# A new map of on-chip memory for an eight-core encoder layer: weight buffers with several terms, and side steps placed anew

**Trace summary.** The page is one execution under the profiler, slowest core; times in us unless marked ns, Lnnn a source line. Parts: engine busy times, 40 slices in busy tenths (PEclk is TensorE's granted clock), DMA queues, the critical chain, the costliest instruction groups (busy, mean ns, idle before and its releaser), DMA issues.

```text
span 946.4 us, 12484 instructions; the slowest of 8 cores (926.3 to 946.4 us)
## 1 busy us (share of the span) xinstructions
PE 859.2 (91%) x4107; PEld 606.9 (64%) x4107; DVE 740.3 (78%) x699; ACT 620.1 (66%) x588; POOL 26.2 (3%) x53
## 2 busy tenths in 40 slices
PE   8999979999999899999999959999987878977987
...
DVE  4536579775769779777899779999887888887886
ACT  4532478645478788665857639978677667666765
...
PEclk9999999999999899999999979999999988989978
DMA  8961299974689999995999989999999999999990
GB/s 233 339 226 45 91 296 326 317 250 170 206 270 337 346 341 328 339 355 204 322 343 337 331 309 321 342 344 336 326 346 344 338 329 348 343 334 334 322 382 26
DMA packets 43502, 278.65 MB, mean 294 GB/s; under 512 B 5356, under 2 KB 5932, under 8 KB 12512
## 3 DMA queue, kind: packets, MB, share of 16 engines
...
HBM read 277.26 MB, written 0.54 MB: 294 GB/s over the span
## 4 chain that ended last, share of the span: by engine, by line
PE 58%; DMA 25%; issue 7%; DVE 5%; ACT 3%; SPq 1%; POOL 1%; ACTq 0%; DVEq 0%; POOLq 0%
PE ps L1247 57%; DMA raw<-w 24%; DVE wlo L830 2%; ACT whi L481 2%; PE ps L1250 2%; DMA x_raw<-xwide 1%; SPq L416 1%; SPq L433 1%; ACT gate_s L481 0%; DVE kT L924 0%; DVE st L1117 0%; DVE k_cv L919 0%; ACT x L666 0%; ACT yT L819 0%; DVE q_cv L879 0%
## 5 line engine op out<-in xcount | busy, mean ns | idle before, releaser
L830 DVE TENSOR_TENSOR wlo<-raw,whi 128x2048 fp32r<-128x2048 f32 (+2 forms) x263 | 564.5, 2172 | 92.4 <-ACT whi L481 90.9
L481 ACT ACTIVATE whi<-raw 128x2048 fp32r<-128x2048 f32 (+2 forms) x263 | 472.7, 1819 | 137.6 <-DMA raw<-w 85.1
L1247 PE MATMUL ps<-whi,x_hi 128*80 128x512 f32 (+1 forms) x224 | 92.7, 414 | 4.3 <-ACT q_tok L481 4.3
L1247 PE MATMUL ps<-whi,x_lo 128*80 128x512 f32 (+1 forms) x224 | 90.5, 404 | 0.0
L1247 PE MATMUL ps<-whi,x1T_hi 128*80 128x512 f32 (+1 forms) x176 | 69.6, 396 | 4.6 <-DVE x1T_lo L830 3.6
L1247 PE MATMUL ps<-whi,x1T_lo 128*80 128x512 f32 (+1 forms) x176 | 69.2, 393 | 0.0
L1247 PE MATMUL ps<-wlo,x_hi 128*80 128x512 f32 (+1 forms) x224 | 61.4, 396 | 0.0
L1247 PE MATMUL ps<-wlo,hT 128*64 128x512 f32 x172 | 48.3, 397 | 13.3 <-DVE wlo L830 13.2
L1247 PE MATMUL ps<-wlo,x_own 128*64 128x512 f32 (+1 forms) x176 | 52.2, 423 | 7.4 <-DVE wlo L830 7.2
L1247 PE MATMUL ps<-whi,x_own 128*128 128x512 f32 (+1 forms) x176 | 56.4, 448 | 0.1
L1247 PE MATMUL ps<-whi,hT 128*128 128x512 f32 (+1 forms) x200 | 56.0, 403 | 0.0
...
## 6 DMA issues: line engine op xcount, KB each, us to landing
...
```

Source lines behind the costliest of these rows:

```text
L481: copy = lambda o, i, **kw: nc.scalar.activation(o, i, ACT.Copy, **kw)
L830: return tt(o, i, high.bitcast(F32), ALU.subtract)
L1247: return nc.tensor.matmul(o, a, b, start=start, stop=stop, skip_group_check=True)
```

**Old kernel.**

- time, median of 3 runs: 944.14 us (943.29 to 961.85)
- profiled execution, its own time: 947.93 us
- span of its slowest core (core 0): 946.4 us (the others 926.3 to 940.0)
- busy: TensorE, VectorE, ScalarE: 859.2 (91%), 740.3 (78%), 620.1 us (66%)
- granted TensorE clock of core 0, mean: 0.953
- DMA: 278.65 MB, mean 294 GB/s
- chain that ended last: TensorE 58%, DMA 25%, issue 7%, VectorE 5%, ScalarE 3%

**Computes.**

```python
def reference(x, w_in, ...):                       # x: 1 x 512 x 2048, float32
    hproj = x @ w_in[l]                            # 2048 -> 3*1024 (attention), 4*1024 (mLSTM q k v o), 16 gates, 2*2048
    na_qkv, ml_q, ml_k, ml_v, ml_o, ml_gates, merge_g = jnp.split(hproj, IN_SPLIT_POINTS, axis=-1)
    y_na = neighborhood_attention(...)             # 16 heads x 64, window 8 x 16 on the 8 x 64 grid
    y_ml = mlstm_branch(...)                       # 4 heads x 256, both directions, conv3 + silu on q and k
    g_na, g_ml = jnp.split(jax.nn.sigmoid(merge_g), 2, axis=-1)
    mixed = g_na * (y_na @ w_branch_na[l]) + g_ml * (y_ml @ w_branch_ml[l])
    x = layer_norm(DEEPNORM_ALPHA * x + mixed @ w_out[l], ln1_g[l], ln1_b[l])
    u = x @ ffn_w_up[l]                            # 2048 -> 2 * 5504
    gate, val = jnp.split(u, 2, axis=-1)
    a = jax.nn.gelu(dwconv_centred(gate, conv_w, conv_b), approximate=False)
    f = (a * val) @ ffn_w_down[l]                  # 5504 -> 2048
    x = layer_norm(DEEPNORM_ALPHA * x + f, ln2_g[l], ln2_b[l])
```

**Patch.** Every tile of on-chip memory gets a new address. A raw buffer can now have several terms: spans of tiles in which it may be used, with other data in its place between them; `ring` picks among them the buffer that is free first. The buffer at 104 is used for tiles 10 to 17 and again from tile 80, those at 112 and 120 from tile 40 and again from tile 106. Counting how far behind the tile that it waits for each tile stands, the DMA may now be ahead by (before / after): 7 / 7 tiles for tiles 8 to 11, 5 / 7 for 12 to 15, 7 / 8 for 18 to 47, 10 / 12 for 54 to 62, 10 / 11 for 63 to 74, 10 / 10 for 75 to 86, 10 / 11 for 87 to 90, 11 or 10 / 12 for 92 to 101, 10 / 13 for 102 to 107, 12 / 14 for 110 to 119, and 12 / 16 from tile 121 to the end. A dictionary `AFTER_FIRST` gives the additional signal that the first DMA of a term waits for. `k_cv` has four buffers in place of two, the second pair for j of 4 and more. Many side steps move, most by half a tile or one tile, in the three tables. The number of `whi` buffers, the distance by which the conversions run ahead, and all arithmetic stay as they were.

```diff
 ACT_AT = {
     ("gate_parts",): 7.5, ("gate_weights",): 5, ("k_centre", 1): 3, ("k_centre", 2): 5, ("k_centre", 5): 9.5,
     ("k_centre", 7): 12.5, ("k_sigmoid", 0): 4, ("k_sigmoid", 2): 6, ("k_sigmoid", 3): 6, ("k_sigmoid", 4): 10,
...
...
-RAW_SLOTS = [(0, 0, 0), (8, 0, 0), (16, 0, 0), (24, 0, 0), (178, 0, 0, 11), (186, 0, 0, 11), (40, 0, 0), (208, 0, 0), (72, 12, T_X_FREE), (80, 12, T_X_FREE),
-             (96, T_MLO + 4, T_MLO), (152, T_MLO + 5, T_MLO), (160, T_MLO + 6, T_MLO, T_BNA + 2), (168, T_BNA, T_MLV),
-             (32, T_OUT + 2, T_BML + 1), (127, T_OUT + 4, T_BML + 1)]
-HI_SLOTS = [(48, 0, 0), (56, 0, 0), (64, 0, 0), (88, 12, T_X_FREE), (104, T_MLO + 4, T_MLO)]
+LAST_MIXED = gate_tile(NCH - 1) - 2
+
+
+RAW_SLOTS = [(40, (0, 0)), (48, (0, 0)), (56, (0, 0)), (64, (0, 0)), (72, (0, 0)), (80, (0, 0)), (88, (0, 0)), (214, (0, 0)),
+             (96, (10, T_X_FREE)), (104, (10, T_X_FREE, 17), (T_MLV, T_MLV - 4)), (136, (T_MLO, T_MLO)), (206, (T_MLO + 2, T_MLO + 2)),
+             (112, (T_MLO, T_MLO, T_MERGE + 3), (T_OUT + 2, T_OUT + 1, LAST_MIXED)),
+             (120, (T_MLO, T_MLO, T_MERGE + 19), (T_OUT + 2, T_OUT + 1, LAST_MIXED)),
+             (178, (T_MLV, T_MLV)), (198, (T_BNA + 5, T_BNA + 1)), (144, (T_BML + 2, T_BML))]
+HI_SLOTS = [(8, (0, 0)), (16, (0, 0)), (24, (0, 0)), (32, (12, T_X_FREE)), (128, (T_MLO + 4, T_MLO))]
+
+
+AFTER_FIRST = {(104, 1): ("s_ps", PAIRS), (206, 0): ("a_done", ML_H), (198, 0): ("ml_y", 1), (112, 1): ("mix_done", 4), (120, 1): ("mix_done", 4)}
 
 
 def ring(slots):
 
     last, count, plan = [None] * len(slots), [0] * len(slots), []
+    entered = set()
     for n in range(NT):
-        free = [k for k, slot in enumerate(slots) if slot[1] <= n <= (slot[3] if len(slot) > 3 else NT)]
-        k = min(free, key=lambda k: slots[k][2] if last[k] is None else last[k] + 1)
-        plan.append((k, count[k], slots[k][2] if last[k] is None else last[k] + 1))
+        free = {}
+        for k, (at, *spans) in enumerate(slots):
+            for turn, (first, since, *until) in enumerate(spans):
+                if first <= n <= (until[0] if until else NT):
+                    free[k] = (since if last[k] is None else max(since, last[k] + 1), turn)
+        k = min(free, key=lambda k: free[k][0])
+        since, turn = free[k]
+        plan.append((k, count[k], since, None if (k, turn) in entered else (slots[k][0], turn)))
+        entered.add((k, turn))
         last[k], count[k] = n, count[k] + 1
     return plan
 
 
-
 X_PIECES = [(0, 1), (1, 1), (2, 1), (3, 1), (4, 2), (6, 2), (8, 4), (12, 4)]
 IN_QUARTERS = (0, 1, NT - 2, NT - 1)
 
 RAW_PLAN, HI_PLAN = ring(RAW_SLOTS), ring(HI_SLOTS)
-X_KEY_FIRST = next(n for n, (_, _, free) in enumerate(RAW_PLAN) if free >= T_X_FREE)
+X_KEY_FIRST = next(n for n, (_, _, free, _) in enumerate(RAW_PLAN) if free >= T_X_FREE)
...
         raw = [sb(f"raw{k}", [P, 4 * COLS], at) for k, (at, *_) in enumerate(RAW_SLOTS)]
         wlo = [sb(f"wlo{k}", [P, 4 * COLS], at, F32R) for k, (at, *_) in enumerate(RAW_SLOTS)]
-        whi = [sb(f"whi{k}", [P, 4 * COLS], at, F32R) for k, (at, _, _) in enumerate(HI_SLOTS)]
-
-        at = [216.0]
+        whi = [sb(f"whi{k}", [P, 4 * COLS], at, F32R) for k, (at, *_) in enumerate(HI_SLOTS)]
+
+        at = [0.0]
...
-        xT_raw = sb("xT_raw", [P, KB, S], 104)
...
-        xT_hi = sb("xT_hi", [P, KB, S], 72, F32R)
...
-        xT_lo = sb("xT_lo", [P, KB, S], 104, F32R)
...
-        xk_raw = sb("xk_raw", [P, KB, KEYS], 96)
...
-        k_cv = [sb(f"k_cv{i}", [P, S], at) for i, at in enumerate((32, 36))]
...
-        g_sig = sb("g_sig", [T, 2 * D], 178)
...
-        mixed = sb("mixed", [T, D], 136)
...
-        x1T_hi = sb("x1T_hi", [P, KB, T], 194, F32R)
...
-        hT = [sb(f"hT{i}", [P, CHUNK, 2 * T_OWN], 190 + 2 * i, F32R) for i in range(2)]
...
+        xT_raw = sb("xT_raw", [P, KB, S], 128)
...
+        xT_hi = sb("xT_hi", [P, KB, S], 96, F32R)
...
+        xT_lo = sb("xT_lo", [P, KB, S], 128, F32R)
...
+        xk_raw = sb("xk_raw", [P, KB, KEYS], 128)
...
+        k_cv = [sb(f"k_cv{i}", [P, S], at) for i, at in enumerate((32, 34, 151.75, 153.75))]
...
+        g_sig = sb("g_sig", [T, 2 * D], 112)
...
+        mixed = sb("mixed", [T, D], 165)
...
+        x1T_hi = sb("x1T_hi", [P, KB, T], 186, F32R)
...
+        hT = [sb(f"hT{i}", [P, CHUNK, 2 * T_OWN], 160 + 2 * i, F32R) for i in range(2)]
...
-        xtok_in = [sem(f"xtok_in{i}") for i in range(len(x_tok))]
+        xtok_in = bias_in + [sem(f"xtok_in{i}") for i in range(4, len(x_tok))]
...
-            for n, (slot, _, free) in enumerate(RAW_PLAN):
+            for n, (slot, _, free, entry) in enumerate(RAW_PLAN):
                 if n in (2, 3):
                     x_piece(4 + n)
...
                     sp.dma_start(xk_raw[:, 4 * piece:4 * piece + 4, :], xkey_d[:, 4 * piece:4 * piece + 4, :]).then_inc(piece_in[piece], 16)
-                if n == next(m for m in range(NT) if RAW_SLOTS[RAW_PLAN[m][0]][0] in (152, 160)):
-                    sp.wait_ge(s["a_done"], ML_H)
+                if entry in AFTER_FIRST:
+                    signal, count = AFTER_FIRST[entry]
+                    sp.wait_ge(s[signal], count)
...
                 if j >= 2:
                     act.wait_ge(s["k_done"], j - 1)
-                nc.scalar.activation(k_cv[j % 2][:, :], ps[:, j, :], ACT.Identity, scale=mlpar[:, 8 + j, 1:2],
+                nc.scalar.activation(k_cv[j % 2 + 2 * (j >= 4)][:, :], ps[:, j, :], ACT.Identity, scale=mlpar[:, 8 + j, 1:2],
                                      bias=mlpar[:, 8 + j, 3:4]).then_inc(s["k_conv_a"], 1)
...
             def xs(k):
-                act.wait_ge(xtok_in[k % len(x_tok)], 16 * (k // len(x_tok) + 1))
+                act.wait_ge(xtok_in[k % len(x_tok)], 16 * (k // len(x_tok) + 1 + 2 * (k % len(x_tok) < 4)))
```

More of the change, by code:

```diff
@@ L84 @@
     ("k_centre", 7): 12.5, ("k_sigmoid", 0): 4, ("k_sigmoid", 2): 6, ("k_sigmoid", 3): 6, ("k_sigmoid", 4): 10,
[L85 to L98, removed]
+    ("k_sigmoid", 6): 13, ("k_sigmoid", 7): 15.5, ("mT", 0): 99, ("mT", 2): 103, ("mT", 3): 105.5, ("merge_gate", 0): 53,
@@ new lines @@
+    ("merge_gate", 2): 60.5, ("merge_gate", 3): 62.5, ("merge_gate", 6): 77, ("merge_gate", 7): 81, ("ml_aT", 0): 28.5,
+    ("ml_aT", 1): 31, ("ml_aT", 2): 38, ("ml_aT", 3): 40.5, ("ml_exp", 0): 23, ("ml_exp", 2): 32.5, ("ml_exp", 3): 35.5,
+    ("ml_norm",): 87.5, ("ml_sum", 0, 0): 24, ("ml_sum", 0, 1): 25, ("ml_sum", 1, 1): 28, ("ml_sum", 2, 0): 33,
+    ("ml_sum", 2, 1): 33.5, ("ml_sum", 3, 0): 35.5, ("ml_sum", 3, 1): 36.5, ("na_exp", 0): 41.5, ("na_exp", 1): 44.5,
+    ("na_exp", 2): 48.5, ("na_exp", 4): 54.5, ("na_exp", 5): 56.5, ("na_exp", 6): 61.5, ("na_pT", 0): 46, ("na_pT", 1): 48.5,
@@ new lines @@
+    ("na_pT", 2): 54, ("na_pT", 4): 60, ("na_pT", 6): 67, ("na_y", 0): 51, ("na_y", 1): 53.5, ("na_y", 2): 57.5,
+    ("na_y", 3): 61.5, ("na_y", 4): 64.5, ("na_y", 5): 66.5, ("na_y", 6): 70.5, ("na_y", 7): 74, ("nk_out", 0): 20.5,
+    ("nk_out", 1): 21.5, ("nk_out", 2): 22.5, ("nk_out", 3): 24, ("nk_out", 4): 27.5, ("nk_out", 5): 30, ("nk_out", 7): 30,
+    ("nq_columns",): 29, ("nq_out", 1): 26.5, ("nv_out", 0): 36, ("nv_out", 1): 39.5, ("o_gate", 1): 46.5, ("q_conv", 0): 16,
+    ("q_conv", 1): 16.5, ("q_out", 0): 13, ("q_out", 1): 14.5, ("q_sigmoid",): 19.5, ("x1_columns", 0): 120.5,
@@ L99 @@
+    ("x1_columns", 1): 120.5, ("x1_columns", 2): 120.5, ("x1_columns", 3): 120.5, ("x80",): 2.5, ("x96", 1): 8.5,
+    ("xk", 0): 10.5, ("xk", 1): 11.5, ("xk", 2): 12.5, ("xs", 0): 74.5, ("xs", 2): 77.5, ("xs", 3): 78.5, ("yml",): 91.5,
 }
 DVE_AT = {
-    ("ax", 1): 79.5, ("ax", 7): 82.5, ("branch_ml", 0): 95.5, ("branch_ml", 1): 98, ("branch_ml", 2): 99.5,
-    ("branch_ml", 3): 102.5, ("branch_na", 0): 90, ("branch_na", 1): 93, ("branch_na", 2): 94.5, ("branch_na", 3): 97.5,
-    ("f_columns",): 10, ("f_tokens",): 12.5, ("k_sides", 1): 3, ("k_sides", 2): 5, ("k_sides", 4): 9.5, ("k_sides", 5): 9.5,
+    ("ax", 1): 79.5, ("ax", 7): 82.5, ("branch_ml", 0): 96, ("branch_ml", 1): 98, ("branch_ml", 2): 99.5,
@@ L104 @@
+    ("branch_ml", 3): 101.5, ("branch_na", 0): 88.5, ("branch_na", 1): 93.5, ("branch_na", 2): 94.5, ("branch_na", 3): 98.5,
+    ("f_columns",): 10.5, ("f_tokens",): 11.5, ("k_sides", 1): 3, ("k_sides", 2): 5, ("k_sides", 4): 9.5, ("k_sides", 5): 9.5,
     ("k_sides", 6): 12, ("k_sides", 7): 13, ("k_silu", 0): 4, ("k_silu", 2): 6, ("k_silu", 3): 6, ("k_silu", 4): 10,
-    ("k_silu", 5): 11, ("k_silu", 6): 13.5, ("k_silu", 7): 15.5, ("mT", 0): 98, ("mT", 1): 101, ("mT", 2): 103, ("mT", 3): 104,
@@ L106 @@
[L106 to L115, removed]
@@ L116 @@
-    ("residual", 3): 117, ("rows",): 8, ("scaled_identity",): 4.5, ("x1_columns", 0): 120.5, ("x1_columns", 1): 121.5,
-    ("x1_columns", 2): 121.5, ("x1_columns", 3): 121.5, ("x80",): 5.5, ("x96", 0): 5.5, ("x96", 1): 8.5, ("xk", 0): 10.5,
-    ("xk", 1): 11.5, ("xk", 2): 12.5, ("xk", 3): 15.5,
```

(136 more changed lines are left out.)

13 lines of the change are left out of this document (8 added, 5 removed).

**Estimate beforehand.** The prediction took the DMA to bound the FFN and TensorE the part before it. From 944.1 us it subtracted 8.7 for banked tiles and 1.5 for the early stretch: about 934 us, range 925 to 943.

**Outcome.** The edit saved 1.4% of the run time.

The changed kernel takes 929.77 us (median of 5 runs, 926.9 to 941.49) against 943.29 us before (5 runs): ratio 0.9864, 95% interval 0.984 to 0.9889. By the ratio that is 12.8 us less (1.36% of 943.29), beside the 10 us that were forecast, inside the range and within 2%. In some executions the cores of a die are granted a lower clock and take longer; the medians here are those of all executions, the ratios and their intervals leave the slow ones out.

What follows compares the result with a forecast made beforehand.

Steps and rivals of the forecast that it cites:

- The bound: In the FFN the DMA, busy all the time at 342 GB/s, sets the end; before the FFN TensorE is the bound.
- a stop counts once, and late ones count: Before the FFN, banking tiles at full buffers counts once, not per tile; only the last DMA stops matter, 12.2 us at most.
- The term of the banked tiles: Last DMA stops before the DMA-bound stretch: greater lead wins about 6 us at 430 to 450 and 2.7 at 560 to 570.
- the stop between 430 and 450 us: Tiles 88 to 98: DMA idle for 9.5 us; lead grows only one or two tiles, winning about 6 us.
- the one between 560 and 570 us: DMA idle for 2.7 us before the DMA-bound stretch; disappears as the FFN lead goes from 12 to 16, winning 2.7 us.
- the side steps (1.5 us): Early convolution stretch, 94.6 to 141.9 us: more lead, `k_cv` buffers and new places may give back 1 to 2 us.
- The way to the other side: Moved attention side steps stop TensorE before tile 88 by 12 us or more; about 947 us, no chance of its own given.

**Why the prediction was right in its sum, and where its terms were off.**

**The main cause.** In the FFN each core's DMA moves 340 GB/s without a gap, so the end is set by how many of the 278.65 MB have landed before. In the changed kernel 168.4 MB have landed by 580 us and before 164.1 (median over the cores): 4.3 MB, at 340 GB/s 12.6 us, where 12.8 us were measured. About half comes from the greater lead (the DMA stopped at full buffers twice, between 420 and 460 us and in the first layer norm, and now hardly stops) and half from the new places of the side steps, which let TensorE come 5.5 us sooner from its first key product (at about 150 us) to its first branch product (291.2 us before, 285.7 after, median over the cores), so that the buffers come free sooner. With the map and the buffers alone the ratio was 0.9919, with the new places of the side steps alone 0.993, with both 0.9864.

**The bound was named rightly.** The prediction held that the FFN is bound by the DMA and that only time in which the DMA stood still earlier can be won. That held. The chain of waits before had 30 us of DMA in every chunk of 37 us. The changed kernel's FFN moves 341 GB/s where 339.5 were moved before (median over the cores, 580 to 860 us). The Trainium skill ("Perfetto Trace Analysis", Roofline) gives 358 GB/s as a core's share of HBM when both cores of a pair read; the median over the cores from 580 to 860 us was 339.5 to 341 GB/s in every kernel timed here, 5% under it, so the trace agrees.

**That a stop counts once, and late ones count, was right.** Closing the two added buffers up to tile 101 brought the first stop back and cost 6.9 us (0.9937 against 0.9864), though all 17 buffers were there in the FFN and TensorE worked as before. Leaving 13 buffers in the FFN brought the stop into the layer norm and cost 6.3 us. So both the lead at tiles 87 to 101 and that of the FFN were needed; one without the other gives about half of the whole gain back. The DMA also still idles for 73.5 of the first 300 us in the changed kernel (median over the cores; 78 before). The greater leads there gave nothing that could be measured: with the new places of the steps, and the lead put back to that of before from tile 75 on only, the ratio was 0.9946 (0.9909 to 0.9982), beside 0.993 with the old map throughout.

**The term of the banked tiles (8.7 us) agrees with what was measured.** The prediction took 6 us for the stop between 430 and 450 us and 2.7 us for the one between 560 and 570 us. The map and the buffers alone gave 7.6 us (5.5 to 9.9 by the interval), and added to the new places of the steps 6.2 us (0.993 to 0.9864 of 943, about 3 us either way). By the bytes of the profiled executions, adding them to the new places gave 2.0 MB by 460 us and 1.1 MB from there to 580 us, 5.8 and 3.2 us. What a stop is worth can't be read from the DMA's idle time in its window alone: of the 8.6 idle us between 420 and 460 us, 7.2 were left with the map and the buffers alone and 3.6 with the new places alone, as a DMA that has come further stops for longer. In the changed kernel 2.0 us are left, and a part of them is a new wait: the first DMA into one of the new buffers waits 4.8 us (core 1) until VectorE has read the tile that lay there, and holds up all DMAs behind it in the same queue. In a variant without that buffer and three more, the DMA was idle there for only 0.4 us.

**The step that failed is the side steps (1.5 us).** The prediction looked for their gain in the convolution stretch, 94.6 to 141.9 us, where TensorE had 5.7 us idle. It has 6.3 us idle there now (core 4, where before it was core 0), and the first key product starts at 150.9 us instead of 149.6. The gain lay behind it: with the new tables alone the kernel was 6.6 us faster (4.3 to 8.8 by the interval), and the new tables added to the new map gave 5.2 us. The trace of before shows where when TensorE's waits are listed: 3.1 us for the softmax's division of head pair 3, at about 310 us, and 2.1 us for the merged columns, at about 490 us. Both are gone. Most of it is the first: moving that single division ahead of the next pair's scores, in the kernel before, gave 0.9926 (0.9895 to 0.9956) and brought the stretch from the first key to the first branch product from 291.2 to 286.1 us. That is more than the wait, because on five cores the granted clock fell behind it, to 0.50 between 316 and 320 us on the slowest core; TensorE lost 3 us on cores without the fall and up to 6.5 with it. What the wait for the merged columns is worth is not shown: no run took it away alone; with all steps moved in place of the one, the last FFN product came 2.2 us sooner, but the ratio was no better, and in the changed kernel the DMA does not stop behind it. So the sum came out 2.6 us short of the 12.8 measured, with the side steps 4 to 5 us too low; the place named for their gain was wrong, and that the sum still lay near is in part luck, as the 8.7 us of the banked tiles were at the upper side of what the buffers gave (6.2 and 7.6).

**The way to the other side did not come.** The prediction's strongest rival had many moved steps stop TensorE by 12 us before tile 88. The steps removed one stop there and made only small ones: TensorE now waits 1.6 to 2.7 us for `f_tok` instead of 1.4, and 1.0 us for `x_lo`. That it reaches the first key product 1.3 us later can't be laid to them, as the kernel with the one later division moved, and nothing before it, reached it 1.6 us later than the kernel before.

**What stays open.** The cores of one execution spread early and stay apart. In the profiled execution of the kernel before the first key product starts at 145.6 to 154.7 us, the first branch product at 435.3 to 447.3 and the last FFN product at 917.1 to 937.1, core 1 first and core 0 last each time. In seven of the eight kernels profiled the core that is first at the first key product is also first at the last FFN product. So what delays a core in the first 150 us does reach the end, and the time is that of the slowest core; what spreads them there was not followed up, and no run changed it.
